# The first block's list of steps dealt anew, in a trunk layer on eight cores

## The diff under test

The list `FIRST` is dealt anew from the middle of its fourth line on: the scores and masks of tile 0 and the meta tokens' steps stand elsewhere, and `ln11`, `ln12`, `ln13` come later. Two pieces that were part of step `rg00` become steps of their own: `un00` (the initial state of the linear attention) and `ws00` (the scaling of four parts of W_out on ACT). GpSimd's first casts wait for tile 0 of x instead of tile 1, tiles 2 and 3 of x are issued only once tile 1 has landed, and the nine casts are dealt 1, 1, 2, 3, 2 over the steps instead of 1, 2, 2, 2, 2.

```diff
 FIRST = """
...
-        vm00 kg00 kg01 q01 lm00 ln10 vn00 vn01 q02 sm00 cm00 kn00 kt00 m010 kx00 am00 rg00 q03 ln11 ln12 rg01 m011 ln13 mk00
-        o00 am01 sc00 kt01 sc01 c010 pv00 c011 sc02 am02 mk01 mk02 o01 sc03 og00 kt02 pv01 t010 ot00
-        mk03 m012 og01 t011 pv02 c012 c013 am03 o02 m013 pv03 op00 n100 sc04 t012 ot01 sc05 mk04 pv04 t013 c100 m100 mk05 og02
+        vm00 kg00 kg01 q01 lm00 sm00 q02 kt00 am00 cm00 kn00 q03 kx00 ln10 vn00 vn01 sc00 sc01 un00 rg00 mk00 mk01 kt01 o00 m010
+        pv00 am01 ln11 rg01 c010 pv01 m011 sc02 o01 mk02 sc03 og00 kt02 am02 ws00 c011 t010 ot00 ln12
+        pv02 mk03 m012 og01 t011 c012 o02 ln13 am03 pv03 c013 m013 op00 n100 sc04 t012 ot01 sc05 mk04 pv04 t013 c100 m100 mk05 og02
...
-    spare, staged = place[("xl", 2, 0)], place[("rg", 0, 0)] + 1
+    spare, staged = place[("xl", 2, 0)], place[("ws", 0, 0)] + 1
...
                     for j in range(4):
+                        if j == 2:
+                            on.wait_ge(m_x[1], 16)
                         sp.dma_start(out=TOK[j][:], in_=x[j * 128:(j + 1) * 128, :]).then_inc(m_x[j], 16)
...
-                    on.wait_ge(m_x[1], 16)
+                    on.wait_ge(m_x[0], 16)
+                    pool.dma_start(out=WGL[:, 0:128], in_=w_glr).then_inc(m_wgl, 16)
                     cast_in(0)
-                    pool.dma_start(out=WGL[:, 0:128], in_=w_glr).then_inc(m_wgl, 16)
...
                     if kind == "ln" and b == 0:
-                        cast_in(2 * i + 1)
-                        cast_in(2 * i + 2)
+                        for c in ((1,), (2, 3), (4, 5, 6), (7, 8))[i]:
+                            cast_in(c)
...
-                    if b == 0 and i == 0:
-                        on.wait_ge(m_wof, 64)
-                        act.mul(out=C32[:, C_GN:C_GN + 1], in_=C32[:, C_GN:C_GN + 1], mul=0.5).then_inc(a_set, 1)
-                        on.wait_ge(a_set, 3)
-                        for k in range(4):
-                            act.activation(out=W_OUT[:, 4 + k, :], in_=WOF[k][:], func=AF.Identity,
-                                           scale=C32[:, C_GN:C_GN + 1]).then_inc(a_set, 1)
+                elif kind == "ws":
+                    on.wait_ge(m_wof, 64)
...
```

More of the change, by code:

```diff
@@ L180 @@
 P_META = meta_counts({"lo": ["lo"], "km": ["km"], "gm": ["gl"], "lm": ["lg"], "cm": ["cu"], "vm": ["vs"], "vn": ["vg{}"], "kn": ["kg"],
-                      "kx": ["kt"], "rg": ["u"]})
+                      "kx": ["kt"], "un": ["u"]})
 A_META = meta_counts({"mm": ["hb"], "lo": ["ht"], "km": ["k0", "km"], "gm": ["gl"], "lm": ["lg"], "sm": ["sp"], "cm": ["eb", "cu"],
                       "kx": ["kh"]})
-D_META = meta_counts({"vm": ["vs"], "vn": ["vg{}"], "kn": ["kg"], "rg": ["u"]})
+D_META = meta_counts({"vm": ["vs"], "vn": ["vg{}"], "kn": ["kg"], "un": ["u"]})
 HALVED = ("gl", "k", "vs", "qg")
@@ L187 @@
          "o": 2, "ot": 1, "op": 2, "t0": 1, "t1": 1, "sc": 3, "pv": 1}
-NBANK.update({"gm": 1, "lm": 1, "cm": 1, "vm": 1, "vn": 1, "kn": 1, "kx": 1, "vg0": 1, "gl0": 1})
+NBANK.update({"gm": 1, "lm": 1, "cm": 1, "vm": 1, "vn": 1, "kn": 1, "kx": 1, "vg0": 1, "gl0": 1, "un": 1})
 Chunk = namedtuple("Chunk", "block name i slot load back before last due")
@@ L237 @@
 BANK_FIRST = {"k0": [[4]], "k": [[4]], "vs0": [[5]], "vs": [[5]], "qg0": [[6], [7]], "qg": [[6], [7]], "kg": [[4], [5]],
-              "sc": [[4, 5, 6], [4, 5]] * 4, "pv": [[7]] * 8, "op": [[4, 5], [6, 7]] * 2}
+              "sc": [[4, 5, 6], [5]] + [[4, 5, 6], [4, 5]] * 3, "pv": [[7]] * 8, "op": [[4, 5], [6, 7]] * 2}
 def bank_plan(order):
@@ L246, in bank_plan @@
         kind, b, i = step
-        k = NBANK.get(kind, 0) - (i % 2 if kind == "sc" else 0) - (kind == "vg" and b == 0) + ((kind, b, i) == ("rg", 0, 0))
+        k = NBANK.get(kind, 0) - (i % 2 if kind == "sc" else 0) - (kind == "vg" and b == 0)
         if b == 0 and kind in BANK_FIRST:
@@ L774, in _ @@
                         ins.then_inc(p_rg if kind == "rg" else p_vg, 1)
[L775 to L783, removed]
+                elif kind == "un":
+                    on.wait_ge(a_meta, A_META["kh"])
+                    on.wait_ge(d_meta, D_META["vg1"])
+                    o = bank(bk[0], d_meta, D_META["u"])
+                    for h in range(4):
+                        p, r = h // 2, 64 * (h % 2)
+                        ins = pe.matmul(o[r:r + 64, p * 128:(p + 1) * 128], lhsT=KHM[:, p * 128 + r:p * 128 + r + 64],
+                                        rhs=VGM[:, h * 128:(h + 1) * 128], start=True, stop=True)
+                    ins.then_inc(p_meta, 1)
                 elif kind == "kt":
@@ L1045, in _ @@
                                        scale=0.5).then_inc(a_tg, 1)
-                    if b == 0 and i == 0:
-                        on.wait_ge(m_wof, 64)
-                        act.mul(out=C32[:, C_GN:C_GN + 1], in_=C32[:, C_GN:C_GN + 1], mul=0.5).then_inc(a_set, 1)
-                        on.wait_ge(a_set, 3)
-                        for k in range(4):
-                            act.activation(out=W_OUT[:, 4 + k, :], in_=WOF[k][:], func=AF.Identity,
-                                           scale=C32[:, C_GN:C_GN + 1]).then_inc(a_set, 1)
+                elif kind == "ws":
+                    on.wait_ge(m_wof, 64)
+                    act.mul(out=C32[:, C_GN:C_GN + 1], in_=C32[:, C_GN:C_GN + 1], mul=0.5).then_inc(a_set, 1)
+                    on.wait_ge(a_set, 3)
+                    for k in range(4):
+                        act.activation(out=W_OUT[:, 4 + k, :], in_=WOF[k][:], func=AF.Identity,
+                                       scale=C32[:, C_GN:C_GN + 1]).then_inc(a_set, 1)
                 elif kind == "kt":
@@ L1265, in _ @@
                                           in1=BTOK[:, c:c + 256].unsqueeze(1).broadcast_to([128, 2, 256]), op=ALU.add).then_inc(d_r, 1)
[L1266 to L1273, removed]
                     for m in range(2):
@@ L1278, in _ @@
                         dve.scalar_tensor_tensor(out=v, in0=TH[m], scalar=1.0, in1=v, op0=ALU.add, op1=ALU.mult).then_inc(d_rg, 1)
+                elif kind == "un":
+                    on.wait_ge(p_meta, P_META["u"])
+                    on.wait_ge(a_meta, A_META["cu"])
+                    dve.tensor_copy(out=U[:], in_=PB[bk[0]][:, 0:256].rearrange("p (k c) -> p k c", k=2)).then_inc(d_meta, 1)
+                    on.wait_ge(d_meta, D_META["u"])
+                    for p in range(2):
+                        ins = dve.tensor_scalar(out=SBF[:, p, :], in0=U[:, p, :], scalar1=EBL[:, 1, p, 3:4], scalar2=None, op0=ALU.mult)
+                    ins.then_inc(d_sbf, 1)
                 elif kind == "am":
```

## What the kernel has to compute

```python
h = layer_norm(jnp.concatenate([meta, x], axis=1), ln_in_g, ln_in_b)   # 16 meta tokens + 4096, width 1024
# hybrid_mixer(h, ...): one input projection, then two groups of heads
proj = jnp.einsum('bld,de->ble', h, w_in) + b_in
q_s, k_s, v_s, q_g, k_g, v_g, r_g, g_lr = jnp.split(proj, cuts, axis=-1)
o_s = sliding_window_gqa(q_s, k_s, v_s, sinks)       # window 128, meta tokens always visible
log_g = jax.nn.log_sigmoid((g_lr @ w_gate_lr2 + b_gate_lr2).astype(jnp.float32)) / GLA_TAU
o_g = chunked_gla(q_g, k_g, v_g, log_g)              # S_t = diag(exp(log_g_t)) S_{t-1} + k_t^T v_t ; o_t = q_t S_t
o_g = rms_norm(o_g, gla_norm_g) * jax.nn.silu(r_g)
mix = jnp.einsum('ble,ed->bld', jnp.concatenate([o_s, o_g], axis=-1), w_out)
h = layer_norm(ALPHA * h + mix, ln1_g, ln1_b)
ffn = jnp.einsum('blf,fd->bld', jax.nn.silu(h @ w_gate) * (h @ w_up), w_down)
h = layer_norm(ALPHA * h + ffn, ln2_g, ln2_b)
return h[:, N_META:]
```

## Baseline

| | |
|---|---|
| time, median of 3 runs | 1504.65 us (1504.58 to 1504.98) |
| the profiled execution's own time | 1512.75 us |
| span of its slowest core | 1511.1 us (cores 1499.0 to 1511.1) |
| TensorE busy over the span | 1468.2 us, 97% |
| DVE / ACT / GpSimd busy over the span | 66% / 37% / 16% |
| TensorE busy in 70 to 80, 80 to 90, 90 to 100, 100 to 110 us | 4.47, 5.97, 8.38, 8.14 us |
| granted TensorE clock there | 0.68, 0.60, 0.83, 1.00 |
| DVE busy there | 9.09, 7.82, 8.80, 7.85 us |
| DMA share in 10 to 50 us, in 70 to 80, in 110 to 120 us | 1.02 to 1.04, 0.79, 0.01 |
| TensorE's waits of 120 to 420 us | 2.9 us on reloaded w_in chunks, 0.3 us on ACT |
| DVE pace in block 0: `ln` / `m0` / `o` / `og` | 3.0 / 1.2 / 1.2 / 1.0 us |
| DVE pace in block 0: `mk`, `am`, `pv` | 0.6 to 0.7 us each |

### One profiled run, no edit

The page is one execution under the profiler, slowest core; times in us unless marked ns, Lnnn a source line. Parts: engine busy times, 40 slices in busy tenths (PEclk is TensorE's granted clock), DMA queues, the critical chain, the costliest instruction groups (busy, mean ns, idle before and its releaser), DMA issues.

```text
span 1511.1 us, 27011 instructions; the slowest of 8 cores (1499.0 to 1511.1 us)
## 1 busy us (share of the span) xinstructions
PE 1468.2 (97%) x9056; PEld 767.6 (51%) x9056; DVE 990.9 (66%) x1799; ACT 562.9 (37%) x1052; POOL 237.3 (16%) x244
## 2 busy tenths in 40 slices
PE   6879999999999999999999999999999999999997
PEld 3535544446445554555545464554644455544444
DVE  6686567666666757667676776767667676762735
ACT  3576333352333433333433433335233343331110
POOL 4121112211011201111011211111101110110102
PEclk9979999999999999999999999999999999999999
DMA  9984989976333462335533464334633444324653
GB/s 182 236 222 108 193 204 214 201 215 216 116 112 130 164 223 98 112 126 182 194 112 112 131 217 156 105 128 150 222 123 112 126 159 163 105 106 150 194 164 119
DMA packets 65569, 238.16 MB, mean 158 GB/s; under 512 B 7550, under 2 KB 7806, under 8 KB 65304
## 3 DMA queue, kind: packets, MB, share of 16 engines
q1 hardware_dynamic: 55068, 198.65, 40.0%
q0 software_dynamic: 10368, 37.79, 12.9%
HBM read 220.71 MB, written 38.80 MB: 172 GB/s over the span
## 4 chain that ended last, share of the span: by engine, by line
PE 89%; DMA 7%; DVE 2%; issue 1%; SPq 1%; POOL 1%; ACT 0%; DVEq 0%; POOLq 0%; ACTq 0%
PE PB L639 61%; PE PB L897 17%; DMA wd_s<-WS 2%; DMA AT<-w_in 2%; PE PB L673 1%; PE PB L914 1%; DMA wi_s<-WS 1%; DMA TOK<-x 1%; PE PB L846 1%; PE PB L848 1%; PE PB L721 1%; DMA WS<-w_fd 1%; PE PB L852 1%; PE PB L867 1%; PE PB L870 1%
## 5 line engine op out<-in xcount | busy, mean ns | idle before, releaser
L639 PE MATMUL PB<-HT,WS 128*128 128x512 bf16 (+1 forms) x3240 | 739.2, 381 | 3.7 <-DMA WS<-wi_s 2.9
L639 PEld LDWEIGHTS PB<-HT,WS 128*128 128x128 bf16 x3240 | 310.2, 98 | 360.9 <-issue 43.7
L897 PE MATMUL PB<-WS,AT 128*128 128x512 bf16 x1328 | 299.3, 381 | 0.0
L583 POOL TENSOR_TENSOR LNS<-LNS,C 128x1 f32<-128x1 f32 (+1 forms) x97 | 140.6, 1450 | 979.4 <-DVE LNS L1114 976.4
L1095 ACT ACTIVATE SGF<-PB 128x512 f32<-128x512 f32 x176 | 105.3, 598 | 361.9 <-PE PB L639 356.4
L1339 DVE SCALAR_TENSOR_TENSOR SGF<-SGF,PB 128x512 f32<-128x512 f32 x176 | 120.7, 686 | 162.1 <-ACT SGF L1095 161.1
L897 PEld LDWEIGHTS PB<-WS,AT 128*128 128x128 bf16 x1328 | 127.4, 98 | 146.4 <-issue 9.5
L1347 DVE SCALAR_TENSOR_TENSOR AT<-SGF,PB 128x512 bf16<-128x512 f32 x176 | 120.4, 684 | 45.6 <-PE PB L639 42.0
L1127 DVE SCALAR_TENSOR_TENSOR TOK<-TOK,LNS,LNC 128x1024 f32<-128x1024 f32 x93 | 119.0, 1281 | 20.5 <-POOL LNS L583 20.4
L964 ACT ACTIVATE HT<-PB 128x1024 bf16<-128x1024 bf16 x64 | 65.0, 1027 | 167.7 <-PE PB L673 167.6
L1117 DVE SCALAR_TENSOR_TENSOR TOK<-TOK,LNS,LNC 128x1024 f32<-128x1024 f32 x96 | 122.5, 1276 | 0.5 <-ACT LNC L928 0.5
(11 more groups left out here) (157 smaller groups left out, 1402.1 us busy)
## 6 DMA issues: line engine op xcount, KB each, us to landing
WS<-gu_s SPq DMA_DIRECT2D x154, 512.0 KB, 3.5
WS<-wd_s SPq DMA_DIRECT2D x77, 512.0 KB, 3.3
WS<-wi_s SPq DMA_DIRECT2D x57, 512.0 KB, 3.8
TOK<-x SPq DMA_DIRECT2D x32, 512.0 KB, 7.3
out<-TOK POOLq DMA_DIRECT2D x28, 512.0 KB, 5.3
WS<-w_gu POOLq DMA_DIRECT2D x16, 512.0 KB, 8.8
gu_s<-WS SPq DMA_DIRECT2D x16, 512.0 KB, 10.9
WS<-w_fd POOLq DMA_DIRECT2D x11, 512.0 KB, 12.1
```

The lines of the kernel that those rows point to most:

```text
L583: pool.tensor_tensor(out=L[:, 20:21], in0=L[:, 20:21], in1=C32[0:L.shape[0], C_NH:C_NH + 1], op=ALU.pow).then_inc(g_rs, 1)
L639: ins = pe.matmul(o, lhsT=l, rhs=r, start=(idx == 0), stop=(idx == n - 1))
L897: ins = pe.matmul(PB[own + j][:, 0:n], lhsT=AT[:, fc, j * 128:(j + 1) * 128], rhs=W[:, w0:w0 + n], start=(fc == 0), stop=(fc == NFC - 1))
```

## Measured

New time over old: 1.0049, so close to no change.

The changed kernel took 1511.93 us (median of 4 runs, 1511.34 to 1513.74), the kernel before, beside it, 1504.82 us (1504.58 to 1505.45). The ratio is 1.0049, with a 95% interval of 1.0031 to 1.0066: slower by 7.1 us.

A forecast was written before the change was run, and what follows sets the result against it. TensorE is busy from about 120 us, so the first 120 us decide; DVE's list paces 70 to 110. First W_out add 4 us late, 1 to 1.5 returned: 1504.65 + 2.85 = 1507.5 us, range 1499 to 1511.

The forecast's parts named there:

- That the kernel gets slower, and by GpSimd holding m011: GpSimd's casts at sc00 wait for chunk 3's write-back, holding ln11's power and m011; slower by over 0.2% given 0.51.
- The size of the hold: Block 0 on GpSimd: landing near 81 to 82, cast 0.5, power 1.5, so m011 at 84 instead of 77.14 us.
- That SyncE cannot issue chunk 3's write-back much earlier: SyncE's queue: issued at 73.50 us before, hardly earlier now, as SyncE stood until 70.79 for chunk 1's landing.
- a gain of weights that come sooner: Start of the kernel: first gate weights come sooner, removing a 2.17 us wait.
- 17.7 us of DVE work behind m011: DVE from m011 to first W_out add: 84 + 17.7 = 101.7 us, against 97.77 before.
- That DVE's later pauses give 1 to 1.5 us back: Behind the first W_out add, 4 us late, DVE's pauses should return 1 to 1.5 us.
- That earlier gains are swallowed by the hold: Before m011: whatever was gained earlier, such as removed waits of 3.68 and 2.17 us, is lost in GpSimd's hold.
- The strongest way to the other side: Write-backs land by about 75 us, GpSimd holds nobody, 3.68 and 2.17 us come through: 1499 us; faster by over 0.2% given 0.28.

## Afterwards

### Why the prediction was wrong

The change moved the scores of tile 0 (step sc00) ahead of the layer norm of tile 1 of block 1 (step ln11, and its last half m011 on DVE) in the one list that every engine walks. GpSimd issues the first casts of feed-forward weights at that step, and it must first wait until w_in chunks 2 and 3 have been written back from the slots that it fills. That wait, 22.2 us in two pieces, stood in front of the power of ln11, which m011 needs. The input of that power was ready at about 77.1 us, and it ran at 87.34. With the casts moved back behind the norms in the changed kernel, and nothing else altered, the ratio to the kernel before fell from 1.0049 to 1.0005; with the same early place given to the casts in the old kernel, and nothing else changed, it rose to 1.0053. This is the main cause, shown both ways: taken out of the changed kernel it is worth 6.6 us, of 7.1 in all. The changed start of the transfers loses another 2.6 to 3.0 us, and the new list by itself gains 1.8 us.

- **That the kernel gets slower, and by GpSimd holding m011: right.** The prediction said that GpSimd would wait for chunk 3's write-back, then take the cast and the power, and that m011 would run late. The trace has 6.36 us of idle DVE in front of m011, released by GpSimd's power. The forecast was 1507.5 us with a range to 1511; measured were 1511.93, above the range. Of the 4.4 us between them, some 3.6 are the hold, which put the first W_out add 7.5 us late instead of 4, and the rest is what did not come back behind it.
- **The size of the hold: the step that failed.** The prediction said "chunk 3's lands near 81 to 82" and put m011 at 84. The second cast, which waits for that landing, was issued at 86.5 us and m011 ran at 87.8 (medians of the cores); cast and power together took 1.3 us, not the 2.0 that were allowed. Two things were left out. The changed start makes all transfers later: with it alone, the reload that waits for chunk 4's landing left at 84.3 instead of 82.8 us. And the first cast, issued as soon as chunk 2 has landed, runs beside chunk 3's and 4's write-backs: that reload left at 87.7 us in the changed kernel and at 84.4 with only the casts moved back, and at 84.9 against 82.8 in the old kernel with the casts moved forward. From the issue of those two write-backs to the reload it took about 12.1 us in both kernels with the early casts, and 8.5 to 9.2 us in the four without (medians of the cores): the first cast delays that landing by about 3 us. The Trainium skill, in "DMA: Bandwidth & Descriptors", section "Issuing engines are not separate DMA queues", says that transfers issued from different engines run on the same 16 DMA engines and interleave; these comparisons, 3.3 and 2.1 us at the reload and about 3 us from the issue, agree.
- **That SyncE cannot issue chunk 3's write-back much earlier: right, but it came later, at 76.13 instead of 73.50 us.** The prediction counted the new start of the transfers only as a gain of weights that come sooner (a wait of 2.17 us before the first gate projection) and had no term for what it loses. The wait for those weights did go, and TensorE began that projection at 18.83 instead of 19.95 us, but with tiles 2 and 3 of x withheld and fewer casts issued early the transfers of the first 20 us carried 0.86 MB less; put into the old kernel alone the start cost 3 us (ratio 1.0020). The prediction counted the gain at the head of the chain and not the bytes that did not move. Which of the two, the withheld tiles or the new deal of the casts, costs the time was not measured.
- **17.7 us of DVE work behind m011: right as a total, but the terms written for it give another.** Measured were 17.6 us to the first W_out add. The terms (three m0 at 1.2, two o at 1.2, two og at 1.0, two ln at 3.0, and 5.7 of masks, products and values) add up to 19.7, which would have made the forecast 1509.5 us. In the changed kernel the first four kinds took 14.0 us, as written, and the six masks, products and values 3.6 us, as their pace of 0.6 us each says, and not 5.7.
- **That DVE's later pauses give 1 to 1.5 us back: wrong.** The first W_out add is 7.5 us later (105.4 against 97.9), and the time 7.1 us, so 0.4 us comes back. In the changed kernel TensorE still waited 1.75 us for DVE behind that add (at 107.09), and its granted clock was 0.67 and 0.83 in 90 to 100 and 100 to 110 us, against 0.83 and 1.00 before, after it had been busy for only 0.74 us of the ten before (slowest core of each). How much of the missing us is clock was not measured apart.
- **That earlier gains are swallowed by the hold: right.** The new list brought the first values of the window attention from 82.49 to 71.80 us, and TensorE worked ahead, with pauses, to about 83.1 us, where it stood for 6.94 us. Without the hold and with the old start the list gains 1.8 us (ratio 0.9988).
- **The strongest way to the other side** needed the write-backs in by about 75 us. They were not: the reload that waits for chunk 4's landing left no sooner than 80.6 us on any core of the kernel before, the changed one and the four variants of them (80.6 with the new list alone, 81.8 in the kernel before), and where GpSimd stood waiting for chunk 2's write-back, which is issued ahead of them, it was not in before 75.3 us.

An engine walks its own instructions in order: the Trainium skill states in "PSUM — Partial Sum Buffer", section "Engine vs sequencer instructions", that the queues of ScalarE, VectorE and GpSimdE are strictly first in, first out. The trace agrees: the power of ln11, whose input DVE had finished by about 77.1 us, ran at 87.34, 0.01 us behind the cast that stood before it.

### What to carry to other kernels

When steps are moved in a list that several engines share, look at each engine's own stream, and above all at what hangs on a moved step by its place alone (here `due`, which no line of the diff touches): a transfer that waits for a slot to be free blocks the small computation behind it, as 22.2 us of waits in front of a power of 0.6 to 1.5 us did here, the last 10.2 of them with the power's input ready. Put such issues behind the computation that others wait for. And when a first transfer is started sooner by holding others back, count the bytes moved in the whole stretch, not the time of the first landing.

### What was not expected of the hardware

In the changed kernel the granted clock of TensorE was 0.66 in 30 to 40 us on the slowest core, where it had been 1.00 before; it is a mixture of the two levels, 1.2 and 2.4 GHz. TensorE had stood for 3.65 us, waiting for a w_in chunk, until 32.85, and eight matmuls behind it (L675, 128x128 each) took 1.06 us, where the same form took 0.61 us at 28.59:

```profile
28.59 0.61 PE L675 MATMUL PB<-C,HB 128*128 128x128 bf16 x8
32.85 1.86 PE L641 MATMUL PB<-HT,WS 128*128 128x256 bf16 x8 [3.65 <-DMA WS<-w_in]
34.51 1.06 PE L675 MATMUL PB<-C,HB 128*128 128x128 bf16 x8
```

In the three kernels with the old start that stretch shows 1.00 on all 8 cores. With the new start it is below 1.00 on all 8 cores of the changed kernel, on 7 where the start stands alone in the old kernel, and on 4 where the casts are moved back in the changed kernel (0.66 to 0.84), so it goes with the start of the transfers, though not on every core. The part of the start's 3 us that is clock and the part that is waiting were not measured apart.
